# One hybrid decoder layer on eight cores: six page gathers moved behind a key store, one block for attention and MLP, heads 14 and 15 reordered

### What is the reference?

```python
def merge(o_sb, o_fx, g_sb, g_fx, w_out):
    lead = o_sb.shape[:2]
    o = jnp.concatenate([rms_norm(o_sb.reshape(*lead, W_SB), g_sb),
                         rms_norm(o_fx.reshape(*lead, W_FOX), g_fx)], axis=-1)
    return o @ w_out

def mlp(x, g, w_up, w_down):
    h = rms_norm(x, g)
    return jnp.square(jax.nn.relu(h @ w_up)) @ w_down

    for l in range(DEPTH):
        hp = rms_norm(xp, norm_attn[l])
        q_sb, k_sb, v_sb, q_fx, k_fx, v_fx, lf = project(hp, w_in[l], b_forget[l], q_norm[l], k_norm[l])
        o_sb, o_fx = prompt_mixers(q_sb, k_sb, v_sb, q_fx, k_fx, v_fx, lf)
        xp = xp + merge(o_sb, o_fx, out_norm_sb[l], out_norm_fox[l], w_out[l])
        xp = xp + mlp(xp, norm_mlp[l], w_up[l], w_down[l])
...
        k_all = jnp.concatenate([gather_pages(cache_k[l], page_table).astype(k_new.dtype), k_new], axis=1)
        v_all = jnp.concatenate([gather_pages(cache_v[l], page_table).astype(v_new.dtype), v_new], axis=1)
...
        o_sb = stick_breaking(q_sb, k_all[:, :, :H_SB], v_all[:, :, :H_SB], qpos, kpos, kvalid)
        o_fx = forgetting_attn(q_fx, k_all[:, :, H_SB:], v_all[:, :, H_SB:], c[:, past:], c,
                               qpos, kpos, kvalid)
```

### Which lines change?

Six gathers of FoX value pages are issued in head 13, after the key store of the last pair, and no longer in head 12. Attention and MLP share one block; their buffers still overlap as before, and the MLP's part of each engine is called at the end of its attention part. The page product, the O tiles, the exponent of head 15 and dec_out 1 take other places, and the page product is scaled and gets the new token's value when it is emptied, so that dec_out 1 needs four matmuls of one column and no second set. The bodies of the four MLP functions hold the instructions of the old phase.

```diff
@@ FILL @@
-    14: out_jobs(2, 3) + [("dec_own",), ("dec_den",), ("dec_pages",)] + out_jobs(4),
-    15: out_jobs(5, 6, 7),
-    16: [("dec_out", 1)],
+    14: out_jobs(2, 3) + [("dec_own",), ("dec_den",)] + out_jobs(4) + [("dec_pages",)],
+    15: out_jobs(5) + [("dec_out", 1)] + out_jobs(6, 7),
@@ GATHERS_AT @@
-    12: [("v", 1, p) for p in range(2, PAGES)],
+    13: [("v", 1, p) for p in range(2, PAGES)],
@@ decoder @@
-            attention_phase(nc, d, b, s, Memory(nc, st))
+            attention_buffers(b, Memory(nc, st))
         with ExitStack() as st:
-            mlp_phase(nc, d, b, s, Memory(nc, st))
+            mlp_buffers(b, Memory(nc, st))
+        attention_semaphores(s, m)
+        mlp_semaphores(s, m)
+        constants(nc, d, b, s)
+        with nc.Block() as block:
+            heads_sync(block, d, b, s)
+            heads_pool(block, d, b, s)
+            heads_scalar(block, b, s)
+            heads_vector(block, b, s)
+            heads_tensor(block, b, s)
@@ heads_scalar @@
         turned_out(14)
+        exponent(15)
         last_turned_out(14)
-        exponent(15)
         values_moved(14)
         turned_out(15)
         last_turned_out(15)
         values_moved(15)
+        act.wait_ge(s["o_summed"], NH)
+        act.wait_ge(s["dve_empty"], emptied(("dec_out", 1)))
+        mlp_scalar(act, b, s)
@@ heads_vector, empty @@
             elif kind == "dec_pages":
-                x3 = cache_slot(b, 0).rearrange("p (h d) -> p h d", d=HD)
-                dve.tensor_tensor(x3, bank.rearrange("p (h d) -> p h d", d=HD), b["pick"][:, :].unsqueeze(2).broadcast_to([P, H_FOX, HD]),
-                                  ALU.mult).then_inc(done, 1)
+                x = cache_slot(b, 0)
+                dve.wait_ge(s["picked"], P // TILE + 1)
+                dve.tensor_tensor(x.rearrange("p (h d) -> p h d", d=HD), bank.rearrange("p (h d) -> p h d", d=HD),
+                                  b["pick"][:, :].unsqueeze(2).broadcast_to([P, H_FOX, HD]), ALU.mult).then_inc(done, 1)
+                dve.wait_ge(done, emptied(job))
+                own = x[0:META + 1, :]
+                dve.wait_ge(s["own_value"], 1)
+                dve.tensor_tensor(own, own, flat(own_value(b)[0:META + 1]), ALU.add).then_inc(s["own_value"], 1)
...
                 half = job[1]
-                cols, out = bank[:, 0:SB_PAIRS], b["o"][:, half * SB_PAIRS:(half + 1) * SB_PAIRS, OWN]
-                if not half:
-                    dve.tensor_copy(out, cols).then_inc(done, 1)
-                else:
...
-                    for h in range(2):
-                        at = slice(h * HD, (h + 1) * HD)
-                        dve.tensor_tensor(out[at], cols[at], factor[at, :, h], ALU.mult).then_inc(s["o_pages"], 1)
-                    dve.wait_ge(s["o_pages"], 2)
-                    last = dve.tensor_tensor(out, out, bank[:, SB_PAIRS:2 * SB_PAIRS], ALU.add)
-                    last.then_inc(done, 1)
+                dve.tensor_copy(b["o"][:, half * SB_PAIRS:(half + 1) * SB_PAIRS, OWN], bank[:, 0:SB_PAIRS]).then_inc(done, 1)
@@ heads_vector, own_share @@
+            dve.tensor_tensor(b["pick"][:, :], b["pick"][:, :], factors[:, 0], ALU.mult).then_inc(s["picked"], 1)
@@ heads_vector @@
+        def gained(k):
+            at = 2 * KT + SB_PAIRS + k
+            dve.tensor_scalar(b["on2"][:, k, :], b["o"][:, SB_PAIRS + k, :], gain[:, at:at + 1], None, ALU.mult
+                              ).then_inc(s["f_gained"], 1)
...
         empty(("dec_den",))
+        own_share()
+        maximum(15)
         turned_out(14)
-        maximum(15)
+        empty(("O", 4))
+        divide(15)
         empty(("dec_pages",))
-        own_share()
-        divide(15)
-        empty(("O", 4))
         sum_values(14)
+        turned_out(15)
         empty(("O", 5))
-        turned_out(15)
+        empty(("dec_out", 1))
+        dve.wait_ge(s["dve_empty"], emptied(("dec_out", 1)))
+        dve.wait_ge(s["o_summed"], NH - 1)
+        for k in range(SB_PAIRS - 1):
+            gained(k)
+        sum_values(15)
+        dve.wait_ge(s["o_summed"], NH)
+        gained(SB_PAIRS - 1)
         empty(("O", 6))
         empty(("O", 7))
-        empty(("dec_out", 1))
-        sum_values(15)
+        mlp_vector(dve, b, s)
@@ heads_tensor @@
                 if half:
-                    pe.wait_ge(s["dve_empty"], emptied(("dec_pages",)))
-                    pe.wait_ge(s["own_value"], 1)
+                    pe.wait_ge(s["own_value"], 2)
...
-                    if half:
-                        last = pe.matmul(bank[:, SB_PAIRS + a:SB_PAIRS + a + 1], flat(own_value(b))[0:META + 1, cols],
-                                         b["ones"][0:META + 1, 0:1], start=False, stop=True, skip_group_check=True)
...
         run(("dec_den",))
-        run(("dec_pages",))
         scores(15)
-        run(("O", 4))
         turn(14, 0)
         turn(14, 1)
-        run(("O", 5))
+        run(("O", 4))
         turn(14, 2)
+        run(("dec_pages",))
         values(14)
-        run(("O", 6))
         turn(15, 0)
         turn(15, 1)
+        run(("O", 5))
+        turn(15, 2)
+        run(("dec_out", 1))
+        values(15)
+        run(("O", 6))
         run(("O", 7))
-        turn(15, 2)
-        values(15)
-        run(("dec_out", 1))
+        mlp_tensor(pe, b, s)
```

More of the change, by code:

```diff
@@ L340, in decoder, with mlp_buffers, mlp_semaphores, attention_buffers @@
         with ExitStack() as st:
-            attention_phase(nc, d, b, s, Memory(nc, st))
+            attention_buffers(b, Memory(nc, st))
         with ExitStack() as st:
-            mlp_phase(nc, d, b, s, Memory(nc, st))
-def attention_phase(nc, d, b, s, m):
+            mlp_buffers(b, Memory(nc, st))
[8 more added lines that the diff above has]
+            heads_tensor(block, b, s)
+def mlp_buffers(b, m):
+    b |= dict(on2=m.buf("on2", SB_PAIRS, NQ), sq=m.buf("sq", SB_PAIRS, NQ), part2=m.buf("part2", NQ), root=m.buf("root", NQ),
+              x1=m.buf("x1", KT, NQ), h2=m.buf("h2", KT, NQ), sq1=m.buf("sq1", KT, NQ), sum1=m.buf("sum1", NQ), r2=m.buf("r2", NQ),
+              u=m.buf("u", FT, NQ), y=m.buf("y", KT, NQ))
+def mlp_semaphores(s, m):
+    names = ("f_sq f_part f_sum f_log f_root f_gained proj rooted added x_scaled x_sq2 x_part x_sum x_log x_root up relu "
+             "squared down scaled y_done y_out").split()
+    s |= {n: m.sem(n) for n in names}
+def attention_buffers(b, m):
     b |= dict(
@@ L366, in attention_phase, with attention_semaphores @@
     b |= dict(o_sq=b["q"][:, 0:SB_PAIRS, :], on=b["q"][:, 0:SB_PAIRS, :])
+def attention_semaphores(s, m):
     names = ("ones built filled copied x_sq x_hi x_lo summed gate_tok gate_proj h_own own_sq own_sum col_sums sums "
@@ L372, in attention_phase @@
              "rows cache_prod after dec_k weighed page_sum picked own_value dec_exp dec_cap dec_log "
-             "dec_sp dec_w own_prod dec_mx dec_e dec_part dec_m dec_f dec_fe o_pages dec_scaled dec_rden new_w").split()
+             "dec_sp dec_w own_prod dec_mx dec_e dec_part dec_m dec_f dec_fe dec_scaled dec_rden new_w").split()
     s |= {n: m.sem(n) for n in names}
[L375 to L381, removed]
 def load_raw(sp, d, b, s, i):
@@ L517, in _ @@
             load_late(sp, d, b, s, late)
+        mlp_sync(sp, d, b, s)
 EARLY = 6
@@ L973, in empty @@
                 half = job[1]
-                cols, out = bank[:, 0:SB_PAIRS], b["o"][:, half * SB_PAIRS:(half + 1) * SB_PAIRS, OWN]
-                if not half:
-                    dve.tensor_copy(out, cols).then_inc(done, 1)
-                else:
-                    dve.wait_ge(s["dec_rden"], 1)
-                    factor = b["dec_f"][:, 0].rearrange("p (a h) -> p a h", h=2)
-                    for h in range(2):
-                        at = slice(h * HD, (h + 1) * HD)
-                        dve.tensor_tensor(out[at], cols[at], factor[at, :, h], ALU.mult).then_inc(s["o_pages"], 1)
-                    dve.wait_ge(s["o_pages"], 2)
-                    last = dve.tensor_tensor(out, out, bank[:, SB_PAIRS:2 * SB_PAIRS], ALU.add)
-                    last.then_inc(done, 1)
+                dve.tensor_copy(b["o"][:, half * SB_PAIRS:(half + 1) * SB_PAIRS, OWN], bank[:, 0:SB_PAIRS]).then_inc(done, 1)
         def own_share():
@@ L1597, in _ @@
         run(("dec_den",))
-        run(("dec_pages",))
         scores(15)
-        run(("O", 4))
         turn(14, 0)
         turn(14, 1)
-        run(("O", 5))
+        run(("O", 4))
         turn(14, 2)
+        run(("dec_pages",))
         values(14)
-        run(("O", 6))
         turn(15, 0)
         turn(15, 1)
-        run(("O", 7))
-        turn(15, 2)
-        values(15)
-        run(("dec_out", 1))
-def mlp_phase(nc, d, b, s, m):
-    N_UP, N_DOWN = FT, KT * (FF // D)
-    ps = b["ps"]
[L1619 to L1626, removed]
-    gain = b["gains"]
[L1629 to L1644, removed]
-            for k in range(KT):
[L1646 to L1684, removed]
-            dve.wait_ge(x_sq, KT)
```

(159 more changed lines are left out.)

### What does the profiler show before the change?

The page is one execution under the profiler, slowest core; times in us unless marked ns, Lnnn a source line. Parts: engine busy times, 40 slices in busy tenths (PEclk is TensorE's granted clock), DMA queues, the critical chain, the costliest instruction groups (busy, mean ns, idle before and its releaser), DMA issues. The chain is left out here.

```text
span 480.5 us, 8312 instructions; the slowest of 8 cores (469.2 to 480.5 us)
## 1 busy us (share of the span) xinstructions
PE 452.6 (94%) x3504; PEld 417.8 (87%) x3504; DVE 231.9 (48%) x415; ACT 169.0 (35%) x310; POOL 67.3 (14%) x78
## 2 busy tenths in 40 slices
PE   7799999899999999999999999777969999999997
PEld 6797998899979989879899889465769999999997
DVE  3893585847568576676445854355234111100000
ACT  3956443540472373662632551241223111100000
POOL 3013100002011110119731043100000000000000
PEclk9999999999999999999999999689679999999999
DMA  7954562312640940062133065941197889888700
GB/s 185 312 175 131 178 179 52 125 45 49 150 134 12 247 116 1 7 216 54 60 104 93 2 183 148 272 145 45 65 345 246 297 278 295 300 293 298 236 11 12
DMA packets 22197, 73.23 MB, mean 152 GB/s; under 512 B 3292, under 2 KB 4576, under 8 KB 22160
## 3 DMA queue, kind: packets, MB, share of 16 engines
q1 hardware_dynamic: 17152, 55.71, 36.5%
q0 software_dynamic: 4992, 16.99, 12.2%
q10 hardware_dynamic: 16, 0.00, 0.0%
HBM read 63.60 MB, written 9.09 MB: 151 GB/s over the span
## 5 line engine op out<-in xcount | busy, mean ns | idle before, releaser
L1297 PE MATMUL ps<-sb_w_hi,sb_h_hi 128*128 128x256 f32 (+3 forms) x240 | 68.7, 286 | 1.6 <-ACT sb_v L648 1.6
L1298 PE MATMUL ps<-sb_w_lo,sb_h_hi 128*128 128x256 f32 (+3 forms) x240 | 67.4, 281 | 0.0
L1299 PE MATMUL ps<-sb_w_hi,sb_h_lo 128*128 128x256 f32 (+3 forms) x240 | 67.3, 280 | 0.0
L1297 PE MATMUL ps<-sb_h_hi,sb_w_hi 128*128 128x348 f32 (+1 forms) x192 | 62.6, 326 | 0.0
L1298 PE MATMUL ps<-sb_h_lo,sb_w_hi 128*128 128x348 f32 (+1 forms) x192 | 61.9, 322 | 0.0
L1299 PE MATMUL ps<-sb_h_hi,sb_w_lo 128*128 128x348 f32 (+1 forms) x192 | 61.8, 322 | 0.0
L1722 PE MATMUL ps<-sb_h,sb_late 128*128 128x129 f32 x512 | 57.5, 274 | 0.0
L1739 PE MATMUL ps<-sb_u,sb_late 128*128 128x129 f32 x512 | 57.4, 274 | 0.0
L1722 PEld LDWEIGHTS ps<-sb_h,sb_late 128*128 128x128 f32 x512 | 57.3, 191 | 0.0
L1739 PEld LDWEIGHTS ps<-sb_u,sb_late 128*128 128x128 f32 x512 | 57.3, 191 | 0.0
L1297 PEld LDWEIGHTS ps<-sb_w_hi,sb_h_hi 128*128 128x128 f32 (+1 forms) x240 | 42.2, 176 | 5.0 <-ACT sb_v L648 1.8
(11 more groups left out here) (258 smaller groups left out, 729.9 us busy)
## 6 DMA issues: line engine op xcount, KB each, us to landing
sb_late<-w_late SPq DMA_DIRECT2D x64, 512.0 KB, 5.5
sb_raw<-w_first SPq DMA_DIRECT2D x22, 512.0 KB, 8.5
k_out<-sb_k POOLq DMA_DIRECT2D x8, 520.5 KB
v_out<-sb_v POOLq DMA_DIRECT2D x4, 1024.0 KB, 5.4
sb_raw<-w_late SPq DMA_DIRECT2D x8, 512.0 KB, 3.3
sb_raw<-x_all SPq DMA_DIRECT2D x4, 521.0 KB, 9.3
sb_v<-x_all SPq DMA_DIRECT2D x4, 521.0 KB, 12.1
sb_cache<-w_v SPq DMA_DIRECT2D x1, 528.0 KB, 10.8
```

The lines of the kernel that those rows point to most:

```text
L1297: pe.matmul(out, hi[0], hi[1], start=start, stop=False, skip_group_check=True)
L1298: pe.matmul(out, hi[0], lo[1], start=False, stop=False, skip_group_check=True)
L1299: return pe.matmul(out, lo[0], hi[1], start=False, stop=stop, skip_group_check=True)
```

### What were the times without the change?

| | |
|---|---|
| time, median of 3 | 481.42 us |
| the profiled execution's own time | 482.19 us |
| its span (slowest core, core 7) | 480.5 us |
| spans of the cores 0 to 7 | 474.7, 469.3, 472.4, 469.2, 478.6, 479.0, 471.8, 480.5 us |
| TensorE (PE) busy | 452.6 us (94%) |
| VectorE (DVE) busy | 231.9 us (48%) |
| ScalarE (ACT) busy | 169.0 us (35%) |
| GpSimd (POOL) busy | 67.3 us (14%) |

### What did the forecast say?

TensorE, busy 94% of the span, was taken to bound the kernel. From 481.4 us, minus 6 (hand-over), 6 (heads 14 and 15) and 3 (gathers), plus 1 (late gathers), gave 467 us, range 461 to 474.

### What happened to the run time?

Change in run time: -3.5%.

| | before | after |
|---|---|---|
| time, median | 481.88 us (480.21 to 489.11, 4 runs) | 466.38 us (462.62 to 475.34, 4 runs) |
| time, median of the 3 runs of each that the ratio uses | 481.42 us | 463.35 us |
| the profiled execution's own time | 482.19 us | 463.35 us |
| its span (slowest core) | 480.5 us (core 7) | 461.6 us (core 4) |
| spans of all cores | 469.2 to 480.5 us | 457.4 to 461.6 us |

The ratio is 0.9647, with a 95% interval of 0.9538 to 0.9756: the kernel is faster, by 15.5 us in the first row and by 18.1 us in the second. In some runs of any kernel here one die shows a lower clock and takes longer: the ratios, and the times from here on other than the ranges in brackets, leave such runs out.

The account below looks back on a forecast made before the run.

Parts of the forecast that it names:

- The hand-over to the MLP: End of attention to first up matmul: tiles O6 and O7 fill the wait for the last values; 14.0 to 8 us, 6 saved.
- Heads 14 and 15: TensorE's 2.79 us wait for VectorE, most of the half-clock stretch and half the decode output's matmuls go: 6 us of roughly 8.
- the stretch at half clock goes with the gap: Heads 14 and 15: without the 2.79 us gap, most of the half-clock stretch, some 9 us long, goes too.
- The gathers: VectorE's 8.61 us key-store wait shortens, with TensorE's 1.59 us wait behind it: 3 us saved; late pages lose 1 us.
- The way to a slower kernel: Late gathers stall the page product over 10 us, heads 14, 15 and projection at half clock: 486 us; slower by over 2% 0.03.

### Why was the prediction right, and which sizes were off?

The forecast was 467 us, faster. Measured were 466.38 us in the median of all four runs, and 463.35 us in that of the three that the ratio uses. Its cause held in the main: gaps of TensorE between the scores of head 14 and the MLP, with half clock behind them. That the number came out so close is in part luck, since two terms were off and their errors nearly cancelled, and one term had the right size for a wrong reason.

The main cause of the gain is that TensorE no longer waits 4.07 us at the hand-over to the MLP, where the barrier between the two blocks had held the engines until the last of them arrived, SyncE with ten weight loads to issue; the other half is the new order of heads 14 and 15, which took the waits and most of the half clock out of them. With these two in place and the gathers alone put back in head 12, the kernel took 467.08 us (ratio 0.9707 [0.9664, 0.9750]), which is 2.9% of the 3.5% (0.9647). Neither does it by itself: one block alone gave 478.10 us (0.8%), the new order alone 476.95 us (1.0%).

**The hand-over to the MLP: size right (6 us forecast, 6.6 measured), reason wrong.** The prediction took TensorE's 4.07 us of idle time for the wait for the last values, which the tiles O6 and O7 would fill. That wait is only 1.4 us: so long TensorE idled on every core with one block and the old order. The rest was the barrier, and the barrier was SyncE, which issues ten weight loads after tile O7, 0.5 to 0.7 us each, before it arrives. With the second block put back into the changed kernel, TensorE idled 7.16 us on the slowest core, while SyncE issued ten loads in 6.16 us, and the kernel took 472.32 us. With those ten loads moved behind the barrier and nothing else changed, the idle time was 0.96 us and the time 465.09 us. The row before that names VectorE as releaser (4.07 <-DVE) is right as far as it goes: TensorE's first projection matmul needs VectorE's gain product. But that product itself stood behind the barrier and started at 352.37 us, 0.42 us after SyncE's last issue. The tiles at the end do fill the 1.4 us, but with a barrier they do harm, because they put off SyncE's loads: this is why block and order are worth more together than apart.

**Heads 14 and 15: 6 us forecast, 5.3 measured on the slowest core.** From the scores of head 14 to the last attention matmul it was 28.8 us and is 23.5, with 5.4 us lost to late pages in it. Without late pages the new order reaches 19.1 to 20.3 us. The difference of 8.5 us (28.8 - 20.3) adds up from rows: 3.8 us of waits, 1.6 us for half of the decode output's matmuls (2.55 us before, 0.95 after), and the rest, about 3 us, from half clock. The step that the stretch at half clock goes with the gap held for the new order, whose clock read 1.00 from there to the end of attention. It did not hold for the gap alone: with filler matmuls in the old order's gap the clock stayed at 1.00 for 8 us, yet the kernel took 481.12 us, ratio 0.9973 [0.9929, 1.0016], since VectorE's emptying of tile O4 stood behind the exponent of head 15, and the clock fell at that next wait. Of these runs only the new order, which moves work on ScalarE and VectorE too, took out both waits. The Trainium skill, in "TensorE: Matmul & The Clock Gate", section "HAM oscillation — how this bites in real kernels", tells the same pattern: a wait for a transfer puts the next batch of matmuls at half clock. The trace before agrees, with a wait for VectorE in the place of the transfer: after the 2.79 us wait the tile took 2.09 us at a granted clock of 0.50 (1.2 GHz), and 1.16 us at 1.00 (2.4 GHz).

**The gathers: 3 us gained and 1 lost forecast, 5.7 to 6.7 gained and 4.4 to 5.4 lost measured.** These two terms are the mis-sized ones, and their errors nearly cancelled: 2 us net forecast, 1.7 us of span measured. The prediction priced the key store's delay by the bytes of three gathers. But the store's wait went altogether: VectorE waited 8.61 us before and 3.80 after, which is only TensorE's own work, and the scores of head 14 started 6.7 us earlier (5.7 against the kernel with the gathers alone put back). On the other side, six gathers issued from 311.9 to 320.4 us landed late for a page product at 322.5 us; it took 7.3 us on the slowest core and takes 1.9 with its pages there. In time, the two kernels differ by 3.7 us (467.08 and 463.35), within the intervals. How the gathers delay a store issued ahead of them is not shown: a 0.5 MB store issued at 276.0 us was waited for until 294.3, with a 1 MB value store and seven gathers issued in between, and with four gathers no core waited long; that the six moved gathers as a group do it is what the runs isolate. The Trainium skill, in "DMA: Bandwidth & Descriptors", section "Queues, rings and completion order", says that the increment of a transfer's semaphore lands only after every earlier write of its DMA engine, across queues, and that the engines take turns between queues. No run here tells whether either is at work in this wait.

**The way to a slower kernel** (pages so late that all the rest runs at half clock) came true in its first part alone: 5.4 us of delay on one core, with the clock at 1.00 throughout.

### What carries over to other kernels?

Before pricing a block boundary, look at what every engine still has to issue ahead of it: a queue engine with ten loads to issue can be the last to arrive, and here moving those loads behind the barrier (465.09 us) was worth as much, within the noise, as removing the barrier. When work is moved to the end of a stage, ask whose issues depend on it. Where a store gates a buffer and gathers share its queue, price the move of the gathers at both ends: what the store gains and when the pages are needed.

### What did the runs show of the hardware?

- A barrier between two blocks cost TensorE 0.92 to 1.01 us on all eight cores once no engine came late.
- SyncE needed 0.48 to 0.69 us for each issue of a 512 KB load with the second block put back (ten in 4.83 to 6.93 us on the eight cores), and 0.66 us on core 4 of the changed kernel (ten in 6.64 us from 337.21 us), where nobody waited for it.
- The end of SyncE's issues set the end of the barrier: on eight cores each of the kernel before, of the second block put back and of the new order alone, the first engine looked at behind it (VectorE, TensorE, TensorE) started 0.41 to 0.68 us after the tenth issue.
- A wait of 1.4 us ahead of the projection, behind 16 matmuls of one column, was followed by a clock of 0.50 (one block alone, core 3), and there the clock had been down until shortly before. Waits of 0.92 to 1.01 us, without such matmuls and with the clock at 1.00 ahead of them on core 4, were not: the first 16 matmuls took 2.02 us on all eight cores (loads behind the barrier).
- The wait for the key store came on the cores of one die only: 5.35 to 10.24 us on cores 4 to 7 in the kernel before, 5.3 to 8.8 us on cores 0 to 3 with the gathers put back, with one block alone and with the new order alone. In the three kernels with the gathers behind the next store VectorE waited 3.80 to 4.58 us at this place on all 24 cores. The die does not belong to the kernel: with the filler matmuls, which come some 40 us after this place, the kernel before had the wait on cores 0 to 3. Why one die and not the other was not tried.
